# Issuing the input tokens ahead of the identity, the vectors and the folded tables in an eight-core encoder layer

### What is the reference?

```python
h = layer_norm(x, ln_emb_g, ln_emb_b)
z = h @ w_in + b_in                     # q, k, v of both attentions, low ranks, gates
y_a = neighbourhood_attention(...) @ w_proj_a
o = gla_chunked(forward) + flip(gla_chunked(backward))   # gated linear attention
y_b = (rms_norm(o) * silu(g_out)) @ w_proj_b
merged = sigmoid(gate_a) * y_a + sigmoid(gate_b) * y_b
h = layer_norm(ALPHA * h + merged @ w_out, ln_a_g, ln_a_b)
ple = (p @ w_ple) * sigmoid(h @ w_ple_gate)
y_c = peer(h, ...)                      # 8 heads x 16 experts per token, rows gathered from HBM
out = layer_norm(ALPHA * h + y_c + ple, ln_b_g, ln_b_b)
```

### What was edited?

The two `dma_start` lines of the identity and of the vectors move from ahead of the four transfers of x to behind them. Nothing else is changed: the number of transfers, their sizes, semaphores and queue are the same, and the folded tables and the weight tiles keep their place.

```diff
-            sp.dma_start(const[:, 0:K_SAME], consts[:, 0:K_SAME]).then_inc(ident_landed, 16)
-            sp.dma_start(vec[:], vectors).then_inc(ident_landed, 16)
             for tt in range(BLOCKS):
                 for half in range(2):
                     a = tt * D + half * (D // 2)
                     sp.dma_start(xn[:, a:a + D // 2],
                                  x_in[2 * tt + half]).then_inc(x_landed[2 * tt + half], 16)
+            sp.dma_start(const[:, 0:K_SAME], consts[:, 0:K_SAME]).then_inc(ident_landed, 16)
+            sp.dma_start(vec[:], vectors).then_inc(ident_landed, 16)
             for r in range(4):
```

### Where does the old version spend its time?

One profiled execution on the slowest core, in us unless ns is written; L12 is line 12 of the kernel. 1 busy time (PEld: TensorE's weight loads), 2 busy tenths in 40 slices (PEclk: granted clock), 3 DMA queues, 4 the chain that ended last, 5 costly groups with the idle time before them and its releaser, 6 DMA issues.

```text
span 794.7 us, 6411 instructions; the slowest of 8 cores (788.5 to 794.7 us)
## 1 busy us (share of the span) xinstructions
PE 521.8 (66%) x2824; PEld 209.6 (26%) x2824; DVE 145.8 (18%) x239; ACT 62.4 (8%) x109; POOL 85.6 (11%) x71
## 2 busy tenths in 40 slices
PE   2999999997988888867665666756531000156655
PEld 2436555644675542212100001101000000000000
DVE  3122000003111001000000001005335787600001
ACT  2244111000020011010000001101000000000000
POOL 0000000000000000000000000000121348732220
PEclk9968888887999788999655555756555555555555
DMA  8999998999999999999999999999999999999994
GB/s 262 332 336 337 332 315 268 325 334 339 340 324 329 340 338 338 335 335 342 337 326 344 339 338 334 336 336 339 338 328 333 339 336 335 339 333 334 335 342 150
DMA packets 36555, 259.73 MB, mean 327 GB/s; under 512 B 4240, under 2 KB 4368, under 8 KB 5424
## 3 DMA queue, kind: packets, MB, share of 16 engines
q1 hardware_dynamic: 27056, 190.81, 71.8%
q0 software_dynamic: 9472, 68.52, 25.5%
HBM read 259.05 MB, written 0.26 MB: 326 GB/s over the span
## 4 chain that ended last, share of the span: by engine, by line
DMA 61%; PE 31%; POOL 2%; DVE 2%; ACT 2%; issue 1%; SPq 0%; POOLq 0%; ACTq 0%; DVEq 0%
PE psum L391 31%; DMA weight_ring<-w_in 15%; DMA weight_ring<-peer_v,expert_index 12%; DMA weight_ring<-peer_u,expert_index 9%; DMA weight_ring<-w_ple_gate 7%; DMA weight_ring<-w_out 7%; DMA weight_ring<-peer_wq 3%; DMA weight_ring<-w_proj_b 3%; DMA weight_ring<-w_proj_a 3%; POOL weight_ring L383 2%; DVE weight_ring L1198 1%; DMA x_normed<-x_in 1%; PE psum L407 1%; ACT h_features L798 0%; DVE decay_logs L955 0%
## 5 line engine op out<-in xcount | busy, mean ns | idle before, releaser
L391 PE MATMUL psum<-weight_ring,expert_weight_sel 128*32 128x512 f32 x256 | 61.9, 1061 | 118.6 <-DMA weight_ring<-peer_v,expert_index 118.6
L391 PE MATMUL psum<-h_features,weight_ring 128*128 128x160 f32 (+2 forms) x544 | 121.3, 391 | 10.9 <-DMA weight_ring<-w_in 10.9
L391 PE MATMUL psum<-weight_ring,h_features 128*32 128x256 f32 (+2 forms) x832 | 121.1, 578 | 9.7 <-DMA weight_ring<-w_in 9.7
L391 PE MATMUL psum<-weight_ring,transposed_a 128*32 128x512 f32 x384 | 80.1, 928 | 58.5 <-DMA weight_ring<-w_ple_gate 30.2
L391 PEld LDWEIGHTS psum<-h_features,weight_ring 128*128 128x128 f32 (+1 forms) x544 | 104.0, 219 | 35.6 <-DMA weight_ring<-w_in 14.0
L383 POOL DMA_INDIRECT weight_ring<-peer_u,expert_index x32 | 44.8, 1399 | 387.2 <-PE psum L391 341.1
L1198 DVE SCALAR_TENSOR_TENSOR weight_ring<-weight_ring,x_normed 128x2048 f32<-128x2048 f32 x32 | 73.3, 2294 | 49.3 <-DMA weight_ring<-peer_u,expert_index 49.1
L391 PEld LDWEIGHTS psum<-weight_ring,h_features 128*32 128x32 f32 (+1 forms) x832 | 33.7, 127 | 82.3 <-issue 60.9
L391 PEld LDWEIGHTS psum<-weight_ring,expert_weight_sel 128*32 128x32 f32 x256 | 6.5, 139 | 174.0 <-issue 88.0
L383 POOL DMA_INDIRECT weight_ring<-peer_v,expert_index x32 | 38.8, 1213 | 57.3 <-PE psum L391 55.7
L391 PE MATMUL psum<-weight_ring,transposed_b 128*32 128x512 f32 x128 | 29.8, 1031 | 17.2 <-DMA weight_ring<-w_out 16.5
(11 more groups left out here) (166 smaller groups left out, 230.6 us busy)
## 6 DMA issues: line engine op xcount, KB each, us to landing
weight_ring<-w_in SPq DMA_DIRECT2D x104, 1024.0 KB, 20.3
weight_ring<-w_proj_b SPq DMA_DIRECT2D x16, 1024.0 KB, 25.4
weight_ring<-w_out SPq DMA_DIRECT2D x16, 1024.0 KB, 26.1
weight_ring<-peer_wq SPq DMA_DIRECT2D x16, 1024.0 KB, 25.9
weight_ring<-w_ple_gate SPq DMA_DIRECT2D x16, 1024.0 KB, 27.2
weight_ring<-w_proj_a SPq DMA_DIRECT2D x8, 1024.0 KB, 26.5
x_normed<-x_in SPq DMA_DIRECT2D x4, 512.0 KB, 7.5
weight_ring<-w_ple SPq DMA_DIRECT2D x2, 1024.0 KB
```

The costliest lines, as they stand in the source:

```text
L391: return pe.matmul(dst, lhs, rhs, start=start, stop=stop, skip_group_check=True)
```

### How fast was the old version?

| what | value |
|---|---|
| time, median of 3 runs | 789.21 us (788.25 to 790.16) |
| profiled execution | 796.84 us |
| span of its slowest core (core 1) | 794.7 us; the eight lie between 788.5 and 794.7 us |
| moved by the DMA engines of core 1 | 259.73 MB, mean 327 GB/s |
| busy on core 1 | TensorE 66%, VectorE 18%, GpSimd 11%, ScalarE 8% |
| chain that ended last, core 1 | DMA 61%, TensorE 31% |

### What happened to the run time?

The edit hardly moved the run time (-0.25%).

| | before | after |
|---|---|---|
| time, median of 20 runs each | 789.32 us (788.23 to 792.40) | 787.53 us (784.35 to 791.22) |
| ratio after / before | | 0.9975, 95% interval 0.9963 to 0.9986 |
| profiled execution | 796.84 us | 787.52 us |
| span of its slowest core | 794.7 us | 785.4 us (core 0; the eight 779.2 to 785.4) |

The change makes the kernel 0.25% faster, 2.0 us (0.0025 x 789.3), with 1.1 to 2.9 us inside the interval. The predicted 788.0 us lies 0.5 us off, its gain of 1.2 us at the low end of the interval. Two profiled spans that differ by 9.3 us are no measure of the change: single executions of one kernel spread by several microseconds, as the runs above show.

What follows compares the result with a forecast made beforehand. Bytes through the DMA engines were taken to set the end. The start's 1.1 us and, on TensorE-held cores, the chain's 1.3 us were alternatives by core, not added; 1.2 off the 789.21 us median gave 788.0 us, range 786.0 to 790.2.

Steps and rivals of the forecast that it cites:

- What bounds the kernel: Whole kernel: bytes through the 16 DMA engines set the end; a compute engine's wait costs only where it starves them.
- the two places: Where DMA engines are starved: the start, up to 6.00 us, and on some cores 100 to 160 us (4.2 us lost).
- The issue of x: SP's queue at the start: each x transfer is issued 0.90 us earlier, with weight tiles issued when they were.
- The start of the DMA engines: From 1.84 to 6.00 us: x in front keeps the queue full, returning 1.1 us, between -0.7 and 2.6.
- The chain to TensorE: Second x through normalisation to first transposes: 1.3 us sooner (0.90 + 0.4), at most 2.97, lasting to 162.5 us on core 1.
- Identity and vectors at nothing: Identity and vectors landing behind x cost nothing, covered by the layer norm with about 1.0 us to spare.
- The late estimate of 12.8 us: Late estimate of when identity and vectors land behind x: last x by 10.7 us plus the identity's own 2.1 us.
- The sum: Slowest core gains 1.1 to 1.3 us; 1.2 from the median gives 788.0 us, counted as no change.
- The page: Start, by the Trainium skill: 0.6 us from issue to first byte, x flowing from 1.35 us, giving 787.5 us.
- More: Rival, start: small rows were the brake; 1.9 to 2.6 us return, chain up to 2.97; 786.9 us; chance 0.22.
- Nothing: Rival, start: x has its own landing delay; DMA engines gain between 0.4 and -0.7 us; 789.3 us; chance 0.23.
- The late identity: Rival, first transpose: identity and vectors land at 17.0 us behind x, transposes 1.9 us later; 791.1 us; chance 0.09.

Runs made afterwards that it cites:

- the start kept and the chain put back: Changed kernel plus one ScalarE activation of 128x2560 ones before the first normalisation, delaying TensorE's first transpose; ratio to the kernel before 1.0007 (0.9988 to 1.0026).
- early table load: Changed kernel plus ScalarE loading the square root's table before it waits for the first statistics; ratio to the kernel before 0.9968 (0.9955 to 0.9982).
- own signal: Against the next-listed but one kernel: identity moved between x's second and third transfer with its own semaphore, vectors behind x; ratio to the kernel before 0.9966.
- chain sooner: Changed kernel plus early table load and the first block of x normalised in two separately signalled halves; ratios to the kernel before 0.9954 and 0.9975.
- chain later: Changed kernel plus three ScalarE activations of ones (128x2560 twice, 128x256 once) before the first normalisation; ratio to the kernel before 1.0040 (1.0019 to 1.0062).

### Why was the prediction right, and where it was not?

**What bounds the kernel.** The rule, that a compute engine's wait counts only where it starves the DMA engines, is what the runs show, and so are the two places. Wrong was how many cores the second place holds. I took cores 0 and 1 of one execution for the exception and the other six for the rule; in the profile after, all eight have the clock of 0.81, in the others two to six. Wrong, too, was 0.81 as a mean of two levels: it is steady in every stretch from 100 to 130 us on those cores. With eight cores and the slowest counting, that makes the chain the term that sets the end.

**The issue of x.** 0.75 instead of 1.65 us, as worked out. That nothing moves before 1.84 us was read a little wrong: the first 5 GB/s of the earlier trace rows fall before it, after 1.70 us.

**The start of the DMA engines, 1.1 us.** The size was right: 0.95 us more moved by 20 us. That it reaches the end was not borne out: with the start kept and the chain put back the time returned to that of before (1.0007, with at most the 0.95 us inside the interval). My reason, argued from the full ring and not shown: the bytes gained at the start are in SBUF earlier, and the ring is full the earlier.

**The chain to TensorE, 1.3 us.** This is the term that failed: 2.3 us measured as a mean of the cores, 1.9 us on core 1 for which it was worked out (15.12 to 13.26). The step was to let the second x land 0.90 us sooner by its issue and 0.4 by a shorter way. Its bound of 2.97 us held on core 1 and in the mean, not on core 0 (3.9). What the runs showed in its place: two small transfers ahead of x cost 1.0 to 1.3 us each on the chain, over twice their 0.45 us on SP's queue. The mechanism for the price, one for one on a core that TensorE holds back, was right above 13 us; below, no further gain could be told.

**Identity and vectors at nothing.** Right: 10.6 and 11.1 us on core 0, and TensorE waits for ScalarE. The late estimate of 12.8 us is 1.7 us too late for core 0 but not for every core: in three executions of the changed kernel the vectors land between 11.1 and 13.0 us, 0.2 to 1.9 us ahead of the first transpose. The cover named, the layer norm, is real and thin: with the chain 0.8 us sooner the wait appears.

**The sum.** 1.1 to 1.3 us by core, 1.2 taken; measured 2.0 with 1.1 to 2.9. That it came so near is partly luck: of its two terms the 1.1 us of the start did not show at the end, and the 1.3 us of the chain, which sets it, were 1.0 us too small in the mean. Of the outcomes I gave most to no change (0.60); the measured 0.25%, with an interval that leaves no change out, belongs by a little to faster by over 0.2%, to which I gave 0.31.

**The page.** By the Trainium skill, "DMA: Bandwidth & Descriptors", section "Latency and other measured facts", some 0.6 us lie between issue and first byte. After the change the first x is issued at 0.75 us, and up to 1.84 us the DMA engines of core 0 moved 18 GB/s in the mean, 33 KB in all; on no core, before or after, does anything move before 1.70 us. That is at least 0.95 us from the start of the issue, so x did not flow from 1.35 us as the estimate by the page had it. From the end of the issue, 0.38 us long, it is 0.57 us, and counted so the page's figure fits; which of the two it means it doesn't say.

**The rivals.** "More" had the chain right (up to 2.97 us) and the end roughly, but by the wrong path, the rate of the DMA engines, of which 0.95 us came back and not 1.9 to 2.6. "Nothing" is refuted: x's delay is not its own, the first x lands 4.2 us after its issue instead of 6.0. The late identity did not come at this size of the lead.

**What stays open.** Why two transfers of so different size cost x the same, and what decides in an execution which cores get the clock of 0.81, which they do in fixed pairs; no run here turns either on or off. Nor is it settled why the time hardly falls below 13 us: the share lost on the slow-clocked cores does go down, to 1.0 us with the own signal, but so small a difference is inside the intervals. The kernels with the chain brought forward beat the kernel before each time. Two of them ran beside the changed kernel, once each, and point opposite ways: the early table load 785.63 against 785.25 us, the chain sooner 785.02 against 786.62 us (intervals 0.9938 to 0.9970 against 0.9969 to 1.0002).

### What carries over to other kernels?

In a stream of weights through a ring, look for the stretch in which the compute engine starves the transfers: whatever shortens its chain from the program's start up to that stretch is worth about its full length, until the stretch no longer holds the slowest core back (here below 13 us), and filling the ring sooner without it showed no gain here. Ahead of the first tensor that the chain waits for, every small transfer costs more than its place in the queue, here 1.0 to 1.3 us each. Before calling a core free of a limit, look at all cores in more than one execution.

### What did the runs show of the hardware?

- Ahead of 512 KB transfers, one of 128 KB and one of 28.5 KB each delayed the chain behind them by 1.0 to 1.3 us (first transposes at 14.4 us with one of them, 15.4 with both, 13.1 with none).
- The same 128 KB landed 2.1 us after issue at the head of the queue and 8.0 us behind 2 MB.
- From 100 to 160 us a core has either a mean granted clock of 0.81 over the whole stretch, with TensorE busy all the time, or one of 0.88 to 0.98 with a DMA share of 0.99 to 1.00; two to eight cores of an execution have the former, and not the same ones in each.
- They have it in pairs: cores 0 and 1, 2 and 3, 4 and 5, 6 and 7 share the level in all 14 profiled executions (0.81 in both or, from 100 to 110 us, 1.00 in both), also where the other pair of the die differs. It can move on within an execution: in the profile with the chain later core 2 has 1.00 from 100 to 130 us and 0.81 from 205 to 235, as has core 3.
- In each of these pairs one core gets its first x well ahead of the other: 5.0 to 5.4 us after issue against 6.1 to 7.7 before the change, 3.4 to 3.8 against 4.5 to 5.2 in three executions after it (16 pairs, no exception). Which of the two it is changes from execution to execution.
